# A hybrid decoder layer on eight cores: k transposed by a DMA, decays folded, and waits moved

**Profile.** One profiled execution on the slowest core, in us unless ns is written; L12 is line 12 of the kernel. 1 busy time (PEld: TensorE's weight loads), 2 busy tenths in 40 slices (PEclk: granted clock), 3 DMA queues, 4 the chain that ended last, 5 costly groups with the idle time before them and its releaser, 6 DMA issues.

```text
span 1267.5 us, 22504 instructions; the slowest of 8 cores (1260.2 to 1267.5 us)
## 1 busy us (share of the span) xinstructions
PE 1186.8 (94%) x7438; PEld 615.5 (49%) x7438; DVE 563.4 (44%) x972; ACT 474.6 (37%) x1060; POOL 381.7 (30%) x472
## 2 busy tenths in 40 slices
PE   5779999999999989899899999999999999899997
PEld 2335444444554444444344445555555555444453
DVE  3553544442222254554421226666666575223335
ACT  3443322331222334334222125656565565222222
POOL 3332222220100010110133344546555364233231
PEclk9999999999999999999999999999999999999999
DMA  8445222222555556656421143437547557551225
GB/s 205 135 84 107 44 34 35 34 34 34 105 96 91 92 106 115 111 108 116 89 41 34 34 101 91 151 108 179 169 132 193 157 139 163 120 154 67 100 101 199
DMA packets 46190, 133.34 MB, mean 105 GB/s; under 512 B 5499, under 2 KB 8507, under 8 KB 41214
## 3 DMA queue, kind: packets, MB, share of 16 engines
q0 software_dynamic: 10080, 56.63, 27.2%
q1 hardware_dynamic: 35998, 75.28, 18.2%
HBM read 159.54 MB, written 28.98 MB: 149 GB/s over the span
## 4 chain that ended last, share of the span: by engine, by line
PE 82%; issue 5%; DVE 4%; DMA 3%; POOL 2%; ACT 2%; DVEq 0%; SPq 0%; ACTq 0%; POOLq 0%
PE bank L346 72%; DMA work<-sret 1%; PE bank L558 1%; PE bank L602 1%; DMA w<-wb 1%; PE bank L722 1%; PE bank L670 1%; PE bank L686 1%; PE bank L526 1%; ACT work L984 1%; POOL ssb L1609 1%; DVE work L1416 1%; POOL work L1658 1%; PE bank L579 1%; PE bank L696 1%
## 5 line engine op out<-in xcount | busy, mean ns | idle before, releaser
L346 PE MATMUL bank<-hT,w 128*128 128x512 bf16 (+1 forms) x3520 | 691.6, 349 | 11.3 <-ACT work L946 4.3
L346 PEld LDWEIGHTS bank<-hT,w 128*128 128x128 bf16 x3520 | 315.4, 98 | 333.6 <-issue 26.6
L346 PE MATMUL bank<-ob,w 128*128 128x512 bf16 (+1 forms) x960 | 198.2, 350 | 5.0 <-DVE work L1225 2.5
L346 PEld LDWEIGHTS bank<-ob,w 128*128 128x128 bf16 x960 | 87.2, 98 | 96.8 <-issue 8.5
L346 PE MATMUL bank<-w,hT 128*128 128x512 bf16 (+1 forms) x576 | 128.9, 367 | 3.1 <-DVE work L1275 3.1
L939 ACT ACTIVATE work<-bank,hbg 128x512 f32<-128x512 f32 (+1 forms) x80 | 49.8, 623 | 188.7 <-PE bank L346 188.7
L1576 POOL TENSOR_TENSOR ob<-work 128x512 bf16<-128x512 f32 (+1 forms) x40 | 44.2, 1105 | 171.5 <-DVE work L1225 153.8
L346 PEld LDWEIGHTS bank<-w,hT 128*128 128x128 bf16 x576 | 55.1, 98 | 51.3 <-issue 3.6
L1632 POOL TENSOR_TENSOR work<-work 128x512 bf16<-128x512 f32 x32 | 40.6, 1269 | 122.3 <-DVE work L1368 122.3
L1498 POOL DMA_DIRECT2D w<-wb x36 | 21.2, 589 | 172.7 <-PE bank L346 164.1
L1266 DVE SCALAR_TENSOR_TENSOR mgd<-work,bank 128x512 bf16<-128x512 f32 (+1 forms) x40 | 23.7, 606 | 98.4 <-ACT work L939 98.4
(11 more groups left out here) (161 smaller groups left out, 1417.0 us busy)
## 6 DMA issues: line engine op xcount, KB each, us to landing
w<-wb POOLq DMA_DIRECT2D x36, 1024.0 KB, 11.1
work<-sret SPq DMA_DIRECT2D x64, 256.0 KB, 3.6
nrs<-work SPq DMA_DIRECT2D x64, 256.0 KB, 2.5
mgd<-xp SPq DMA_DIRECT2D x16, 512.0 KB, 6.5
work<-cmk POOLq DMA_DIRECT2D x16, 512.0 KB, 10.0
work<-cmv POOLq DMA_DIRECT2D x16, 512.0 KB, 8.3
work<-xp SPq DMA_DIRECT2D x16, 512.0 KB, 6.1
yp<-work SPq DMA_DIRECT2D x16, 512.0 KB, 2.9
```

The lines of the kernel that those rows point to most:

```text
L346: ins = pe.matmul(out, lhsT=lhs(k), rhs=rhs(k), start=k == 0, stop=k == 7)
```

**Timings so far.**

| | before |
|---|---|
| time, median of 3 runs | 1271.35 us (1267.13 to 1312.67) |
| the profiled execution | 1269.8 us, span of the slowest core 1267.5 us |
| granted TensorE clock, mean | 0.985 to 0.991 on the eight cores |
| PE busy | 1186.8 us (94%) |
| DVE, ACT, POOL busy | 563.4, 474.6, 381.7 us |
| chain that ended last | PE 82%, issue 5%, DVE 4%, DMA 3%, POOL 2%, ACT 2% |

**Reference program.**

```python
h = rms_norm(x, norm_g)
z = h @ w_in                      # rq, rk, rv, rg, cu, cb, cc, cg, mq, mg, gl
...
q = rotary(rq, pos); k = rotary(rk, pos) * (RET_DK ** -0.5)
...
def step(S, blk):                 # per head; gamma_h = exp(lg)
    qc, kc, vc = blk
    s = jnp.einsum('bihd,bjhd->bhij', qc, kc) * inner[None]       # inner = gamma^(i-j), i >= j
    o = (jnp.einsum('bhij,bjhe->bihe', s, vc)
         + jnp.einsum('bihd,bhde->bihe', qc, S) * q_dec[None, :, :, None])      # gamma^(i+1)
    S = (S * chunk_dec[None, :, None, None]
         + jnp.einsum('bjhd,bjhe->bhde', kc * k_dec[None, :, :, None], vc))     # gamma^(C-1-j)
    return S, o
...
o = o * lax.rsqrt(jnp.mean(o * o, axis=-1, keepdims=True) + EPS) * ret_norm_g
```

**Patch.** The transposes of k on TensorE and their four scaled copies on ScalarE are replaced by one transposing DMA in each step, issued by SP between the stores of the sample states. The decays leave q, k and the mask: V is scaled by gamma^(127-j)/16 as it is copied, the mask is the constant gamma^-128 at and below the diagonal, q is used undecayed (two buffers for it), and the outputs, then off by a factor of each row, are put right by a row's own constant under the root of the norm (epsC). In retention the first state matmul goes ahead of the transposes of the output. In the memory attention two quads of sample work and the transposes of Ps change places. The squares of x are taken one item earlier, x tiles 4 and 5 are loaded after the first weight block, and projection 1 begins in other PSUM banks and waits for item 38, not 39, in its first groups.

```diff
...
-    maskC = np.where(diff[None] >= 0, np.exp(lg64[:, None, None] * np.maximum(diff, 0.0)[None]), 0.0) / 16.0
-    qdecC = np.exp(lg64[:, None] * (j[None, :] + 1.0))
+    maskC = np.where(diff[None] >= 0, np.exp(-128.0 * lg64)[:, None, None], 0.0)
+    epsC = EPS * np.exp(-2.0 * lg64[None, :] * (j[:, None] + 1.0))
...
-        rq = H(2048, 1024); rk = H(2560, 1024); rqd = H(3072, 1024)
+        rq = [H(2048, 1024), H(3072, 1024)]; rk = H(2560, 1024)
...
-        kdt = H(4096, 1024).rearrange("p (c e) -> p c e", c=4)
+        kdt = H(4096, 1024).rearrange("p (x e) -> p x e", x=8)
...
-        scr = [kdt[:, i, :] for i in range(2)]
+        scr = [H(11264 + i * 128, 256) for i in range(2)]
...
                     ins = pe.matmul(bank[6 + x][0:34, c * 128:(c + 1) * 128], lhsT=tl[:, 4 * x + c, :], rhs=idf[:, :], start=True, stop=True)
                 ins.then_inc(*tail_mm.up(x))
 
+        def pbank(b, q, x=0):
+            return bank[(2 * q + x + (4 if b == 1 else 0)) % 6]
+
         def pe_project(pe, b, q0=0):
             for q in range(q0, 40):
                 pe_pgroup(pe, b, q)
...
                     pe.wait_ge(*(av_out.at(12 + g, 1) if g < 4 else sf_out.at(3)))
 
             if q < 3:
-                if b == 1:
+                if b == 1 and q < 2:
+                    pe.wait_ge(*(pre_out.at(39) if q else silu_out.at(38)))
+                    if q == 0:
+                        pe.wait_ge(*cb_out.at(38))
+                elif b == 1:
                     pe.wait_ge(*silu_out.at(39))
                     pe.wait_ge(*cb_out.at(39))
                 elif q == 0:
...
                                             rhs=KT[:, h * 2 + d, :], start=d == 0, stop=d == 1)
                     ins.then_inc(*at_mm.up(i, x))
                 last = i == 15
+                if g == 3:
+                    pe_quad(pe, h, 4)
+                    pe_quad(pe, h, 5)
                 if not last:
                     pe_mq(pe, i + 1)
                     pe_mg(pe, i + 1, 0)
...
                     pe_mg(pe, i + 1, 1)
                     if g == 3:
                         pe_msq(pe, h + 1)
-                    if g == 2:
-                        pe.wait_ge(*s_p.at(h))
-                        for m in range(2):
-                            ins = pe.transpose(out=bankh[7][:, 512 + m * 128:512 + (m + 1) * 128], in_=Ps[:, m * 128:(m + 1) * 128], identity=idb[:])
-                        ins.then_inc(*sp_tr.up(h))
-                    else:
+                    if g != 2:
                         pe_quad(pe, h, 2 * g)
                         pe_quad(pe, h, 2 * g + 1)
                 else:
...
                                         start=m == 0, stop=m == 1)
                     ins.then_inc(*av_mm.up(i, e))
                 if g == 2:
-                    pe_quad(pe, h, 4)
-                    pe_quad(pe, h, 5)
+                    pe.wait_ge(*s_p.at(h))
+                    for m in range(2):
+                        ins = pe.transpose(out=bankh[7][:, 512 + m * 128:512 + (m + 1) * 128], in_=Ps[:, m * 128:(m + 1) * 128], identity=idb[:])
+                    ins.then_inc(*sp_tr.up(h))
             pe_sfin(pe, 3)
 
         def pe_sfin(pe, h):
...
                 pe.wait_ge(*r_prod.at(s, c // 2, 3))
             mm8(pe, bank[c][:], lambda k: hT[:, k, g * 512 + c * 128:g * 512 + (c + 1) * 128], lambda k: w[:, k, :]).then_inc(*vg_mm.up(s, c))
 
-        def pe_kt(pe, s):
+        def pe_sc(pe, s):
             pe.wait_ge(*r_rot.at(s, 1, 1))
             if s > 0:
                 pe.wait_ge(*o_norm.at(s - 1))
             for c in range(4):
                 for d in range(2):
-                    ins = pe.transpose(out=bankh[4][:, c * 256 + d * 128:c * 256 + (d + 1) * 128], in_=rk[:, d * 512 + c * 128:d * 512 + (c + 1) * 128], identity=idb[:])
-            ins.then_inc(*kt_tr.up(s))
-
-        def pe_sc(pe, s):
-            for c in range(4):
-                for d in range(2):
                     ins = pe.matmul(bank[5][:, c * 128:(c + 1) * 128], lhsT=rk[:, d * 512 + c * 128:d * 512 + (c + 1) * 128],
-                                    rhs=rq[:, d * 512 + c * 128:d * 512 + (c + 1) * 128], start=d == 0, stop=d == 1)
+                                    rhs=rq[s % 2][:, d * 512 + c * 128:d * 512 + (c + 1) * 128], start=d == 0, stop=d == 1)
             ins.then_inc(*rs_mm.up(s))
 
         def pe_st(pe, s, c):
 
             if c == 0:
                 pe.wait_ge(*v_out.at(s, 3))
-                pe.wait_ge(*kt_out.at(s, 3))
+                pe.wait_ge(*kt_in.at(s))
             elif c == 1:
                 pe.wait_ge(*rs_out.at(s))
             else:
                 pe.wait_ge(*st_out.at(s, c - 2))
             for d in range(2):
-                ins = pe.matmul(bank[4 + c % 2][:, d * 256:(d + 1) * 256], lhsT=kdt[:, c, d * 128:(d + 1) * 128], rhs=vtm[:, c, :], start=True, stop=True)
+                ins = pe.matmul(bank[4 + c % 2][:, d * 256:(d + 1) * 256], lhsT=kdt[:, d * 4 + c, :], rhs=vtm[:, c, :], start=True, stop=True)
             ins.then_inc(*st_mm.up(s, c))
 
         def pe_out(pe, s):
             g = s % 4
-            pe.wait_ge(*qd_out.at(s))
             for c in range(4):
                 if c % 2 == 0:
                     pe.wait_ge(*st_out.at(s, 2 + c // 2))
...
-                        ins = pe.matmul(o, lhsT=rqd[:, d * 512 + c * 128:d * 512 + (c + 1) * 128], rhs=Sbf[(4 * s + c) % 5][:, d, :], start=False, stop=d == 1)
+                        ins = pe.matmul(o, lhsT=rq[s % 2][:, d * 512 + c * 128:d * 512 + (c + 1) * 128], rhs=Sbf[(4 * s + c) % 5][:, d, :], start=False, stop=d == 1)
...
-                pe_kt(pe, s)
...
+                pe_st(pe, s, 0)
                 if s > 0:
                     pe_ot(pe, s - 1)
-                pe_st(pe, s, 0)
...
                     return a if g < 4 else a.rearrange("p (b t) -> p b t", t=8)
                 cur = pre[i % 4][:, 2:514] if g < 4 else preS[c % 2][:, :, 2:10]
                 q = 4 * i
-                if i > 0:
-                    act_xstat(act, i - 1)
                 if g == 1 and 2 <= c < 4:
                     t = c - 2
                     act.wait_ge(*m_in[t].at(t))
...
                 if i < 7:
                     act_xlo(act, 2 * i + 4)
+                act_xstat(act, i)
...
 
         def act_project(act, b, q0=0):
             if b == 1:
-                act.wait_ge(*ob_cv.at(39))
+                act.wait_ge(*ob_cv.at(38))
             for q in range(q0, 40):
+                if b == 1 and q == 2:
+                    act.wait_ge(*ob_cv.at(39))
                 act_pgroup(act, b, q)
                 if b == 1 and q % 10 == 9:
                     for x in range(2):
...
             act.wait_ge(*vg_mm.at(s, c))
             if s == 0 and c == 0:
                 act.wait_ge(*merged.at(2, 39))
-            act.copy(out=vtm[:, c, :], in_=bank[c][:, 0:256]).then_inc(*v_out.up(s, c))
+                act.wait_ge(*hc_in.at())
+            act.activation(out=vtm[:, c, :], in_=bank[c][:, 0:256], func=AF.Copy, scale=kdecC[:, s // 4:s // 4 + 1]).then_inc(*v_out.up(s, c))
             if c == 1 and s > 0:
                 act.wait_ge(*o_norm.at(s - 1))
             act.activation(out=gate[(4 * s + c) % 5], in_=bank[c][:, 256:512], func=AF.Silu).then_inc(*rg_silu.up(s, c))
-
-        def act_kt(act, s):
-            act.wait_ge(*kt_tr.at(s))
-            if s == 0:
-                act.wait_ge(*hc_in.at())
-            else:
-                act.wait_ge(*o_sq.at(s - 1, 3))
-            for c in range(4):
-                act.activation(out=kdt[:, c, :], in_=bankh[4][:, c * 256:(c + 1) * 256], func=AF.Copy, scale=kdecC[:, s // 4:s // 4 + 1]).then_inc(*kt_out.up(s, c))
 
         def act_ot(act, s):
             h, g = s // 4, s % 4
...
                     dve.reciprocal(out=rd_s, in_=rd_s).then_inc(*s_rec.up(h))
                     dve.wait_ge(*s_rec.at(h))
                     dve.tensor_scalar(out=Ps, in0=Ps, scalar1=rd_s, scalar2=0.5, op0=ALU.mult, op1=ALU.mult).then_inc(*s_p.up(h))
-                    dve.wait_ge(*sp_tr.at(h))
-                    dve.wait_ge(*mz.at())
-                    if h > 0:
-                        dve.wait_ge(*sc_sum.at(h - 1, 7))
-                    for m in range(2):
-                        ins = dve.tensor_copy(out=diag(pms, m), in_=four(bankh[7][:, 512 + m * 128:512 + (m + 1) * 128]))
-                    ins.then_inc(*sp_out.up(h))
                 if g == 3:
                     dve.wait_ge(*sc_sum.at(h, 7))
                     dve.wait_ge(*sgs_out.at(h))
...
                     if i == 0:
                         dve.wait_ge(*y_mm.at(1, 39))
                     dve.tensor_tensor(out=ob[:, h * 2 + e, sl(g)], in0=bank[4 + e][:], in1=mg[(i % 2) * 2 + e], op=ALU.mult).then_inc(*av_out.up(i, e))
+                if g == 2:
+                    dve.wait_ge(*sp_tr.at(h))
+                    dve.wait_ge(*mz.at())
+                    if h > 0:
+                        dve.wait_ge(*sc_sum.at(h - 1, 7))
```

(69 more changed lines are left out.)

**After the run.** Run time went up by 2.0%.

The changed kernel takes 1292.91 us (median of 4 runs, 1288.23 to 1303.45) against 1270.51 us before: a ratio of 1.0197, 95% interval 1.0106 to 1.0287. It is slower, by one to three per cent, and all four runs lie above the range that was forecast (1233 to 1283 us).

The account below looks back on a forecast made before the run. TensorE was taken as the bound, busy 1186.8 of 1267.5 us. Gains of 24.7 us less 10 us for the new DMA gave a net 15 us less: 1256 us, between 1233 and 1283.

Parts of the forecast that it names:

- the price of the new DMA: Retention: the DMA that turns k around lands in 4.3 us against 3.7 us of slack, adding 0.6 us per step, 10 us.
- The strongest way to a slower kernel: Retention: the transposing DMA takes about 9 us to land, stalling TensorE 5.3 us each step; kernel near 1331 us.
- Eight transposes of k less in each step: Retention: removing them saves 0.45 us of TensorE's time per step, 16 times, 7.2 us.
- The wait of 5.9 us at the transposes of the output: Retention: a 0.4 us state matmul now precedes these transposes, which waited for the last new state; about 5 us go.
- The transposes of P in the memory attention: Memory attention: they move behind the value matmuls, so about 4 us of their 8.9 us wait in four places go.
- x and the start of projection 1: Transposes of x wait 6 us less for normed tiles (19.2 us before); the 3.1 us conv projection wait loses 2.5 us.

**Why the prediction was wrong.**

The main cause of the measured outcome: in the six of the 16 steps of retention that load a weight block, GpSimd issued the load of 1 MB within a microsecond of the transposing DMA, and both went through the same 16 DMA engines from two queues. Where they met, the transposition's packets of 256 bytes went one for one with load packets of 8192 bytes and 624 ns. On the slowest core its transfer took 5 to 15 us in four of these six steps, not 1.4, and in the other two its last small packets were held up. TensorE stood for 42.7 us in six waits on that core (28.6 to 43.8 us on all), and lost more by the clock that the standing cost. Holding each of these loads back until the transposition had landed, and changing nothing else, brought the wait to 0.5 us and the kernel from 1292.9 to 1236.9 us, where the kernel before took 1267.5 us.

The step that failed is the price of the new DMA: a landing of 4.3 us in every step, 0.6 us of stall each, 10 us in all. The median landing was 4.3 us, and on the slowest core the ten steps without a load have no stall at all. But an even stall per step was the wrong form. The estimate was built on a plain load of 256 KB that landed in 2.9 us, read from a stretch of the kernel before (808 to 830 us) in which no weight load ran; issue, a load already under way and the transposition were allowed 1.4 us together. What else of the kernel goes to the DMA engines in the same microseconds, from another queue, was not priced. In place of 10 us the runs show 52.1 us: retention of 371.8 us with the loads where they were and 319.7 us with them held back. Of this 10.4 us are busy time, since the same 2307 matmuls took 323.4 us with the stalls (granted clock 0.94 on average) and 313.1 us without them (1.00); the other 41.8 us are idle time, nearly all of it the wait.

The trace of the kernel before already showed such a price, on plain transfers. In the window 880 to 893 us, beside a weight load, the same kind of 256 KB load landed after 11.0 us. At the end of retention the load of a sample state, issued at 1065.84 us with weight loads issued at 1065.41 and 1067.25 us, landed after 18.9 us, and TensorE stood for it (DMA issues of 880 to 893 us and of 1065.6 to 1067 us, and the wait):

```profile
work<-sret SPq DMA_DIRECT2D x3, 256.0 KB, 11.0
...
work<-sret SPq DMA_DIRECT2D x1, 256.0 KB, 18.9
...
1085.64 0.17 PE L711 MATMUL bank<-work 128*128 128x8 bf16 x1 [4.83 <-ACT work L1019]
```

So a meeting does not need the transposing DMA to be slow (whether its longest one, 15 us, does stays open); what is new is that TensorE waits for this transfer with 3.7 us of slack. The change itself set the meetings up: it took the 2.1 us product of q with its decay from between GpSimd's rotation of k and the weight load, so that the load came with the transposition. Whether a load only those 2 us later would have missed it was not tried; in two of the six steps the load came after the data and still held up the 4-byte packets that end the transfer.

The strongest way to a slower kernel was named as a landing of 9 us in each step, 1331 us. The kind was right, a late transposition; but it is late in six steps, not in sixteen, and the loss of 52.1 us compares with the 85 us that were worked out.

The terms of the gain:

- Eight transposes of k less in each step, 7.2 us: right. With them put back and the DMA gone, retention took 326.9 us against 319.7 us with the DMA left alone, and the kernel 6.9 us more.
- The wait of 5.9 us at the transposes of the output, 5 us: the wait went, but only about 1 us was won (retention of 327.9 us before, 326.9 us with the new order and k still transposed on TensorE). Idle time fell by 4.5 us, but the same 2435 matmuls took 320.7 us of busy time in place of 317.2 us at the same granted clock of 1.00. The state matmuls of two chunks, which had run back to back, now stand apart; that this is the 3.5 us is likely, and not shown alone.
- The transposes of P in the memory attention, 4 us, for which the forecast counted on the wait falling from 8.9 us: it fell to 3.6 us. But other waits grew, so that the stretch from projection 1 to retention, which holds the memory attention, lost only 2.8 us of idle time. It became 8.1 us shorter all the same (445.6 to 437.5 us), because the same 2590 matmuls took 5.3 us less (425.4 to 420.1 us) at a granted clock of 1.00 in place of 0.98. The forecast had no such term; that part is luck.
- x and the start of projection 1, 6 and 2.5 us: the stretch up to projection 1 became 9.9 us shorter (300.2 to 290.3 us). The second term was right (the wait fell from 3.1 to 0.6 us). The first was right in size by luck: the wait of the transposes of x fell only from 19.2 to 18.1 us, as one transpose of x early in the conv stage now waits 6.4 us and the later tiles wait 3.9 us from 45 us on in place of 11.0 us. What was won instead is a wait of 3.5 us for the first weight block and 1.7 us of the first wait of all, for the identity, and 3.6 us of busy time (266.0 to 262.4 us for the same 1476 matmuls), while the wait of projections for transposed x grew from 0.9 to 3.5 us.
- Not counted at all: behind retention 6.7 us went (193.8 to 187.1 us). Most of it is the wait of 4.8 us for the sample state shown above: the change moved the two weight loads of the last step behind GpSimd's last product for the sample states, and the wait is gone.

Together the change was worth 1267.5 - 1234.7 = 32.8 us of span with the loads held back, where 24.7 us were forecast before the price of the DMA, and the meetings took back more than that.

**What to carry to other kernels.**

When a transfer is put on a path with a few microseconds of slack, its price is not its landing alone: list every other queue that can be busy in those microseconds, above all bulk loads with large packets (here 8192 bytes in 624 ns), read the landing of a like transfer where such a load runs (11.0 us here, not 2.9), and where the two can meet order them by a semaphore. A wait that sits in few places (42.7 us in six) is read by what is special in these places; the median landing looked harmless. And a difference between cores that do the same work is a hint at timing accidents, not at work: 21.3 us here, and 4.8 us once the loads were held back.

**What the runs showed of the hardware.**

- A transposing DMA of 128 x 1024 bf16 within the core's memory (SBUF) went as 1024 packets of 256 bytes; with the weight loads held back its transfer took 1.3 to 3.9 us (median 1.5 over all cores and steps), and on the slowest core it landed 3.1 to 5.8 us after its issue. Its issue held SP for 1.22 us, where a plain load or store took about 0.38 us. The Trainium skill, "Advanced Engine Details and Errata", section "X-Bar Transpose (TRN2)", calls transposing DMAs as fast as ordinary ones. The landings agree with the loads held back: 3.5 us in the median, against 4.8 us for a plain 256 KB load of the sample states in the same stretch, some of these beside a weight load.
- Beside a weight load both kinds are slow. In the kernel before, plain 256 KB loads landed after 11.0 us (median of three, 880 to 893 us); in the changed kernel, the transposing DMA landed after 9.8 to 10.5 us in the three steps of the slowest core in which the load had started first. Over all eight cores the transfer took 4.9 to 8.2 us in these 24 steps. In the 24 steps in which the transposition was issued first, its 256-byte packets were through in 1.3 to 2.3 us in 20, and in the other four took 4.1, 9.6, 15.1 and 15.1 us.
- In the longest meeting the DMA engines moved almost nothing, though the recorded times of their packets fill them (113% of the 16 engines' time on the one queue, 13% on the other). The DMA view of 942 to 950 us in the changed kernel, in 40 slices (busy tenths, GB/s):

```profile
DMA  0020292292290039905902902902902902900192
GB/s 0 1 41 0 42 14 42 42 23 42 42 17 1 19 68 108 23 0 44 22 0 42 15 0 42 17 0 42 20 0 42 26 0 42 18 0 1 26 643 85
```

  Nearly every slice of 0.2 us moved 0 to 44 GB/s, in short pulses; four in ten of the 256-byte packets were recorded at over 600 ns, up to 1265 ns, the rest mostly at 18 to 31 ns. Here the load met a transposition that was under way (its first packet came at 936.40 us, the load's at 937.86 us); three others on that core, whose first packets already met the load, took 4.9 to 6.8 us. That the engines waited for one another would fit, but no run shows it. Why this meeting took 15 us stays open.
